# Outer products of the samples' state by one selector matmul, with the decay on ScalarE and half-sized steps

**Trace summary.** How to read it: one execution, slowest core, us unless ns; L and a number is a source line. 1 busy time by engine, 2 the same in 40 slices (tenths; PEclk the granted TensorE clock), 3 DMA queues, 4 the chain that set the end, 5 groups by cost and what they waited for, 6 DMA issues and landing times.

```text
span 1746.8 us, 31085 instructions; the slowest of 8 cores (1719.6 to 1746.8 us)
## 1 busy us (share of the span) xinstructions
PE 1656.3 (95%) x10747; PEld 1043.3 (60%) x10856; DVE 746.1 (43%) x1507; ACT 657.2 (38%) x1187; POOL 406.2 (23%) x588
## 2 busy tenths in 40 slices
PE   6999999999989989899999999999999899999998
PEld 3566666565545556566665666666655456666665
DVE  4432223525445535456363445345344445422225
ACT  3431023274545643323242442332645446410113
POOL 4000000334444314245001001103344443000000
PEclk9999999999999999999999999999999999999999
DMA  9147363342524348696957998862324133253242
GB/s 212 26 96 111 49 103 55 51 76 44 98 33 78 73 94 210 181 252 162 238 170 176 226 261 212 217 188 52 74 66 101 32 71 68 50 103 67 50 85 98
DMA packets 53828, 201.23 MB, mean 115 GB/s; under 512 B 6622, under 2 KB 19038, under 8 KB 43950
## 3 DMA queue, kind: packets, MB, share of 16 engines
q0 software_dynamic: 15840, 103.82, 35.3%
q1 hardware_dynamic: 37694, 95.23, 16.2%
q10 hardware_dynamic: 144, 0.21, 0.1%
HBM read 256.71 MB, written 47.25 MB: 174 GB/s over the span
## 4 chain that ended last, share of the span: by engine, by line
PE 82%; DMA 6%; DVE 4%; ACT 3%; issue 3%; POOL 1%; SPq 0%; DVEq 0%; ACTq 0%; POOLq 0%
PE pb L717 28%; PE pb L730 18%; PE pb L879 6%; PE pb L899 6%; PE pb L890 6%; PE pb L916 5%; DMA U<-sret 3%; PE po L815 2%; PE pb L672 2%; PE psU L823 2%; PE sx L648 1%; PE psU L972 1%; DMA hB<-xP 1%; PE po L962 1%; DMA nrs<-U 1%
## 5 line engine op out<-in xcount | busy, mean ns | idle before, releaser
L717 PE MATMUL pb<-xn,wring 128*128 128x352 bf16 (+2 forms) x4224 | 644.3, 311 | 10.5 <-DVE hC L1404 6.2
L717 PEld LDWEIGHTS pb<-xn,wring 128*128 128x128 bf16 x4224 | 414.3, 98 | 235.7 <-issue 16.6
L730 PE MATMUL pb<-hC,wring 128*128 128x352 bf16 (+2 forms) x2112 | 318.4, 310 | 0.1
L1404 DVE TENSOR_TENSOR hC<-pb,sg 128x352 bf16<-128x352 f32 (+2 forms) x264 | 136.4, 517 | 418.8 <-PE pb L717 358.4
L1111 ACT ACTIVATE sg<-pb 128x352 bf16<-128x352 f32 (+2 forms) x264 | 120.1, 458 | 468.1 <-PE pb L717 466.5
L730 PEld LDWEIGHTS pb<-hC,wring 128*128 128x128 bf16 x2112 | 206.3, 98 | 107.1 <-issue 0.6
L1404 DVE TENSOR_TENSOR hB<-pb,hB 128x352 f32<-128x352 f32 (+2 forms) x168 | 85.5, 516 | 123.4 <-PE pb L730 85.6
L1404 DVE TENSOR_TENSOR hA<-pb,hA 128x352 f32<-128x352 f32 (+1 forms) x168 | 85.4, 515 | 114.9 <-PE pb L730 77.0
L890 PE MATMUL pb<-wring,xn 128*128 128x512 bf16 (+1 forms) x522 | 129.9, 392 | 1.2 <-issue 0.2
L899 PE MATMUL pb<-xn,wring 128*128 128x352 bf16 (+1 forms) x768 | 123.5, 310 | 0.0
L879 PE MATMUL pb<-xn,wring 128*128 128x352 bf16 (+1 forms) x768 | 122.1, 312 | 0.0
(11 more groups left out here) (166 smaller groups left out, 1721.0 us busy)
## 6 DMA issues: line engine op xcount, KB each, us to landing
wring<-w_gu POOLq DMA_DIRECT2D x44, 1024.0 KB, 11.0
U<-sret SPq DMA_DIRECT2D x64, 512.0 KB, 8.4
nrs<-U SPq DMA_DIRECT2D x64, 512.0 KB, 8.2
wring<-w_in POOLq DMA_DIRECT2D x24, 1024.0 KB, 10.1
wring<-w_d POOLq DMA_DIRECT2D x16, 768.0 KB, 11.4
wring<-w_d POOLq DMA_DIRECT2D x16, 640.0 KB, 12.3
wring<-w_out POOLq DMA_DIRECT2D x8, 1024.0 KB, 10.4
hA<-xP SPq DMA_DIRECT2D x2, 1408.0 KB, 23.5
```

The source lines that it names most:

```text
L717: m = h.matmul(p[:, 0:n], lhsT=wv[:, k, o:o + 128], rhs=xn[:, k, c0:c0 + n], start=k == 0, stop=k == 7)
L730: m = h.matmul(p[:, 0:n], lhsT=wv[:, k, o:o + 128], rhs=C.b(hc, hs, c0, n), start=k == 0, stop=k == nk - 1)
L1404: return h.tensor_tensor(out=o, in0=a, in1=b, op=op)
```

**Old kernel.**

| what | value |
|---|---|
| time, median of 3 runs | 1747.99 us |
| the profiled execution's own time | 1748.53 us |
| span of its slowest core (core 6) | 1746.8 us |
| spans of the other cores | 1719.6 to 1744.2 us |
| granted TensorE clock, core 6 | 0.989 |
| busy: TensorE, weight loads | 1656.3 us (95%), 1043.3 us (60%) |
| busy: VectorE, ScalarE, GpSimd | 746.1 us (43%), 657.2 us (38%), 406.2 us (23%) |
| chain that ended last | PE 82%, DMA 6%, VectorE 4%, ScalarE 3% |

**Task.**

```python
def ret_chunk(q, k, v, s0, log_g):
    # q, k (B, C, H, dk); v (B, C, H, dv); s0 (B, H, dk, dv); for samples C = 1
    # S_t = gamma * S_{t-1} + k_t^T v_t ;  o_t = q_t S_t
    ...
    s_new = (jnp.exp(c * log_g)[None, :, None, None] * s0
             + jnp.einsum('bjhd,bjhe->bhde', k * kdec[None, :, :, None], v))
    return o, s_new

def swiglu(x, w_gate, w_up, w_down):
    return (jax.nn.silu(x @ w_gate) * (x @ w_up)) @ w_down

# DEC_BATCH = 128, RET_HEADS = 4, RET_KDIM = 256, RET_VDIM = 512, D_MODEL = 1024, SEQ = 2048
# gamma_h = 1 - 2^(-5-h); new states are an output, new_ret_sample
```

**Change tried.** TensorE no longer forms the outer product. One matmul per sample, with a selector (ones on the sample's row, zeros elsewhere) as its weights, copies the sample's v to all 128 partitions of one bank of `psU`; samples take the two banks in turn. k, transposed, is a scalar for each partition (`ksf`), and VectorE computes v * k + state in one operation for each half of 512 columns. The decay gamma is now applied by ScalarE, in place, also in halves; so is the cast. The masks of k on GpSimd give way to two selectors built once. The loads are issued three samples ahead in place of two, behind the store of the sample, into the same 4 slots.

```diff
+        SEL = [kmask[i][:].rearrange("p a b -> p (a b)").rearrange("p (r m) -> p r m", r=8) for i in range(2)]
+        AT_SCALE, AT_SPREAD, AT_UPDATE, AT_CAST, AT_DOT = (0.0, 0.5), 0.4, (0.7, 0.9), (1.2, 1.7), 2.2
 # TensorE, samples
                         q.wait_ge(*qspread.at(hd))
-                        q.wait_ge(*sstate.at(16 * hd + b))
                         for c in range(2):
+                            q.wait_ge(*sstate.at((16 * hd + b, c)))
                             m = h.matmul(p[:, :], lhsT=qm[:, c, 16 * b:16 * b + 128], rhs=snb[b % 2][:, c, :],
                                          start=b == 0 and c == 0, stop=b == 15 and c == 1)
...
-                        yield base + 1 + 2 * b
-                        key = ('su', 16 * hd + b)
-                        p = state_bank(key)
-                        q.wait_ge(*smask.at(4 * hd + b // 4))
-                        for c in range(2):
-                            m = h.matmul(p[:, c, :], lhsT=kmask[b // 4 % 2][:, b % 4, c * 128:(c + 1) * 128], rhs=vx[hd][:, :], start=True, stop=True)
-                        m.then_inc(*pe_state.up(key))
+                        yield base + AT_SPREAD + 2 * b
+                        u = 16 * hd + b
+                        if u >= 2:
+                            q.wait_ge(*state.at(('su', u - 2, 1)))
...
+                        q.wait_ge(*spread.at(b // 8))
+                        h.matmul(psU[:, u % 2, :], lhsT=SEL[b // 8][:, b % 8, :], rhs=vx[hd][:, :],
+                                 start=True, stop=True).then_inc(*pe_state.up(('su', u)))
                         if b:
-                            yield base + 2 + 2 * b
+                            yield base + AT_DOT - 2 + 2 * b + 0.3
                             dot(b - 1)
 # ScalarE, once for each head (retention of the first half)
-                    h.copy(out=kdS[hd][0:32, :].rearrange("p (c n) -> p c n", c=2), in_=k_ap(0)[0:32]).then_inc(*kdec.up(('me', hd)))
+                    q.wait_ge(*qkrot.at((0, hd, 1, 0)))
+                    h.copy(out=ksf[:, hd, :, :], in_=k2_ap(0, hd, 0, 16)).then_inc(*acon.up(('ksf', hd)))
 # ScalarE, samples
-                        yield base + 2 + 2 * b
-                        q.wait_ge(*state.at(('su', u)))
...
-                        h.copy(out=snb[b % 2], in_=uv(u % 4, 0, 1024).rearrange("p (c e) -> p c e", c=2)).then_inc(*sstate.up(u))
+                        for c in range(2):
+                            yield base + AT_SCALE[c] + 2 * b
+                            q.wait_ge(*s_ld[u % 4].at(u))
+                            uc = uv(u % 4, 512 * c, 512)
+                            h.activation(out=uc, in_=uc, func=ACT.Copy, bias=0.0, scale=gam[hd]).then_inc(*sscaled.up((u, c)))
+                        for c in range(2):
+                            yield base + AT_CAST[c] + 2 * b
+                            q.wait_ge(*state.at(('su', u, c)))
...
+                            h.copy(out=snb[b % 2][:, c, :], in_=uv(u % 4, 512 * c, 512)).then_inc(*sstate.up((u, c)))
 # VectorE, samples
-                        yield base + 1.5 + 2 * b
...
-                        q.wait_ge(*pe_state.at(('su', u)))
-                        q.wait_ge(*s_ld[u % 4].at(u))
-                        stt(tv, tv, gam[hd], psU[:], ALU.mult, ALU.add).then_inc(*state.up(('su', u)))
+                        for c in range(2):
+                            yield base + AT_UPDATE[c] + 2 * b
+                            q.wait_ge(*pe_state.at(('su', u)))
+                            q.wait_ge(*sscaled.at((u, c)))
+                            q.wait_ge(*acon.at(('ksf', hd)))
+                            stt(tv[:, c, :], psU[:, u % 2, :], ksf[:, hd, c, b:b + 1], tv[:, c, :], ALU.mult, ALU.add).then_inc(*state.up(('su', u, c)))
 # GpSimd
-                tt(kmask[m % 2][:], kdS[hd][:].unsqueeze(1).to_broadcast([128, 4, 256]), i16, ALU.mult).then_inc(*smask.up(m))
+                tt(SEL[i], onesb[:].unsqueeze(1).to_broadcast([128, 8, 128]), i16, ALU.mult).then_inc(*spread.up(i))
 # SyncE, samples
                 if h0 == 0:
                     load(0)
                     load(1)
+                    load(2)
...
-                        yield base + 1 + 2 * b
-                        if u + 2 < 64:
-                            load(u + 2)
-                        yield base + 1.8 + 2 * b
-                        q.wait_ge(*state.at(('su', u)))
+                        yield base + 1.1 + 2 * b
+                        q.wait_ge(*state.at(('su', u, 1)))
                         h.dma_start(out=nrs[b, hd], in_=uv(u % 4, 0, 1024)).then_inc(*s_st[u % 4].up(u))
+                        yield base + 1.9 + 2 * b
+                        if u + 3 < 64:
+                            load(u + 3)
```

More of the change, by code:

```diff
@@ L346, in build_program @@
         kmask = [SB("kmask%d" % i, [128, 4, 256], BF16) for i in range(2)]
-        kdS = [SB("kdS%d" % i, [128, 256], BF16) for i in range(4)]
+        ksf = SB("ksf", [128, 4, 2, 16], F32)
         vx = [SB("vx%d" % i, [128, 512], BF16) for i in range(4)]
@@ L376, in build_program @@
         silu, vcopied, gsilu, pcopied = SG("silu"), SG("vcopied"), SG("gsilu"), SG("pcopied")
-        squared, logged, kdec, sbf, normed_o, sstate = SG("squared"), SG("logged"), SG("kdec"), SG("sbf"), SG("normed_o"), SG("sstate")
+        squared, logged, kdec, sbf, normed_o, sstate, sscaled = SG("squared"), SG("logged"), SG("kdec"), SG("sbf"), SG("normed_o"), SG("sstate"), SG("sscaled")
         gnorm, acon = SG("gnorm"), SG("acon")
@@ L382, in build_program @@
         pooled, qspread, vcon, vsteps = SG("pooled"), SG("qspread"), SG("vcon"), SG("vsteps")
-        qkrot, qcross, power, gated, gcon, halos, gstep, doubled, smask = SG("qkrot"), SG("qcross"), SG("power"), SG("gated"), SG("gcon"), SG("halos"), SG("gstep"), SG("doubled"), SG("smask")
+        qkrot, qcross, power, gated, gcon, halos, gstep, doubled, spread = SG("qkrot"), SG("qcross"), SG("power"), SG("gated"), SG("gcon"), SG("halos"), SG("gstep"), SG("doubled"), SG("spread")
         x_in = [SG("x_in%d" % i, 16) for i in range(6)]
@@ L430, in freed @@
             if kind == 'me':
-                return kdec.at(key)
+                return kdec.at(('kdx', key[1]))
             if kind == 'gn':
@@ L565, in q2_ap, with k2_ap @@
             return reg(half, h).bf(0).rearrange("p (k n) -> p k n", k=2)[:, :, c0:c0 + n]
+        def k2_ap(half, h, c0, n):
+            return reg(half, h).bf(1).rearrange("p (k n) -> p k n", k=2)[:, :, c0:c0 + n]
         def v_ap(half, h, t):
@@ L795, in first_state @@
                 if half == 0:
-                    q.wait_ge(*kdec.at(('me', hd)))
+                    q.wait_ge(*kdec.at(('kdx', hd)))
                     v_ready(0, hd, 8)
@@ L800, in first_state @@
                 else:
+                    if hd == 0:
+                        q.wait_ge(*state.at(('su', 63, 1)))
                     q.wait_ge(*r_ld[hd % 2].at(hd))
@@ L966, in samples @@
                     for b in range(16):
-                        yield base + 1 + 2 * b
-                        key = ('su', 16 * hd + b)
-                        p = state_bank(key)
-                        q.wait_ge(*smask.at(4 * hd + b // 4))
-                        for c in range(2):
-                            m = h.matmul(p[:, c, :], lhsT=kmask[b // 4 % 2][:, b % 4, c * 128:(c + 1) * 128], rhs=vx[hd][:, :], start=True, stop=True)
-                        m.then_inc(*pe_state.up(key))
+                        yield base + AT_SPREAD + 2 * b
+                        u = 16 * hd + b
+                        if u >= 2:
+                            q.wait_ge(*state.at(('su', u - 2, 1)))
+                        else:
+                            q.wait_ge(*sbf.at((0, 3, 7)))
+                        q.wait_ge(*spread.at(b // 8))
+                        h.matmul(psU[:, u % 2, :], lhsT=SEL[b // 8][:, b % 8, :], rhs=vx[hd][:, :],
+                                 start=True, stop=True).then_inc(*pe_state.up(('su', u)))
                         if b:
-                            yield base + 2 + 2 * b
+                            yield base + AT_DOT - 2 + 2 * b + 0.3
                             dot(b - 1)
-                    yield base + 33
+                    yield base + 32.5
                     dot(15)
@@ L1298, in samples @@
                     for b in range(16):
-                        yield base + 2 + 2 * b
                         u = 16 * hd + b
-                        q.wait_ge(*state.at(('su', u)))
[L1302 to L1307, removed]
-                        h.copy(out=snb[b % 2], in_=uv(u % 4, 0, 1024).rearrange("p (c e) -> p c e", c=2)).then_inc(*sstate.up(u))
+                        for c in range(2):
[6 more added lines that the diff above has]
+                            q.wait_ge(*state.at(('su', u, c)))
+                            if u == 0:
+                                q.wait_ge(*gated.at((0, 3, 7)))
+                            if b >= 2:
```

(24 more changed lines are left out.)

**Forecast.** TensorE was taken to bound the samples' stage, busy 504.4 of 529 us. From 1748.0 us, less 13.8 for matmuls, less 4 for bank waits, plus 5 for new stops, came 1735 us, range 1722 to 1747.

**Effect.** The kernel now needs 0.56% more time.

The changed kernel takes 1758.34 us (median of 20 runs) beside 1747.97 us for the kernel before: ratio 1.0056, 95% interval 1.0031 to 1.0080. It is slower by some 10 us; 1735 us was forecast.

A forecast was written before the change was run, and what follows sets the result against it.

The forecast's parts named there:

- TensorE's work: Samples' stage: one of two outer-product matmuls per sample goes, 64 at 0.215 us, taking 13.8 us off.
- The bank waits: Samples' stage: TensorE waited 6.3 us for VectorE to free the state bank; alternating banks should save say 4 us.
- I charge 5 us of new stops: Samples' stage: state loads needed earlier, by ScalarE before silu, and the dot following the cast more closely add 5 us.
- the way to the other side: Samples' stage: late loads hold ScalarE and silu, VectorE's 23.8 us of waits reach TensorE whole; less 13.8, about 1758 us.
- the rival's number: About 1758 us for the whole kernel, the time named by the way to the other side.
- ScalarE's added work: Samples' stage: scaling 1024 columns per sample, some 67 us, perhaps 85 us with the halves' overhead; ScalarE still keeps up.

**Why the prediction was wrong.**

**Main cause.** State loads that land late now stop TensorE. With all loads as they are the changed form took 1758.3 us beside 1748.0 us: 10.4 us slower. Then, in both kernels, the large loads of the next half's input x (blocks of 1408 KB) were moved from ahead of the state loads and the state loads were cut to 16 of 1024 columns: the changed form took 1732.2 us and the old form 1744.0 us, 11.7 us faster. All operations on the engines in the samples' stage are the same in both comparisons, so 22 us hang on the loads. The waits of TensorE in the profiled executions (mean of the 8 cores, 600 to 1210 us) say where they arrive: for the FFN's products in hC 19.0 us after the change and 2.9 us before, for hB 9.9 and 1.5 us. Its wait for the weights' loads hardly moved (4.8 and 4.1 us).

**TensorE's work: about the right size, and not all of it arrived.** The prediction took 13.8 us off, 64 matmuls at 0.215 us. With the loads out of the way the changed form was 11.7 us faster; in the profiled executions of that pair TensorE's busy time in the stage was 10.8 us less and its idle time 2.8 us more. In the real kernel the busy time of the stage fell by only 8.6 us (552.9 to 544.3 us, mean of the cores), and its granted clock from 0.991 to 0.975. The sum had no term for the clock. After the stop of 11.15 us, 16 matmuls took 4.36 us in place of 2.55 us, and the slice of 20 us that holds that stop had a mean granted clock of 0.74, between the levels of 1.2 and 2.4 GHz. The Trainium skill, page "TensorE: Matmul & The Clock Gate", section "HAM oscillation — how this bites in real kernels", describes the same pair: a wait for a DMA costs its own length, and the matmuls behind it then start at the low clock; the trace agrees.

**The bank waits: gone, but not shown to be the two banks' work.** The prediction took off 4 us of the 6.3 us in which TensorE waited for VectorE to free the state bank on core 6 (2.6 us on the mean of the cores). After the change none is left on any core. But none was left either when only the decay moved to ScalarE and the old outer products with their banks stayed, as TensorE then stopped elsewhere.

**"I charge 5 us of new stops": the step that failed.** Against the 4 us of bank waits this left 1 us of added idle time in the sum. TensorE's idle time in the stage rose by 23.0 us (18.9 to 41.9 us, mean of the cores). The prediction named the mechanism, late loads that hold ScalarE and the silu behind it, and with the 23.8 us that VectorE had waited for loads as its price came to 1758 us, which is what was measured; but it set this down as the way to the other side, outside its range of 1722 to 1747 us, and took the small charge as the likely case. That the rival's number fits is partly chance: the waits did not stay at 23.8 us but grew to 62.0 us on core 6 (12.5 to 49.8 us on the mean of the cores), of which a part reached TensorE. ScalarE's added work, forecast at 85 us, measured 71.1 us (209.4 to 280.5 us in the stage, mean of the cores), and it cost TensorE little: 2.8 us of idle time stayed between the two forms once the loads were small and x stood apart.

**What makes the loads late for this form.**
- The load is needed earlier. Its first user was VectorE's update at position 1.5 of a sample; now it is ScalarE's scaling at position 0. For the first load ScalarE stood ready at 639.1 us (654.26 less 15.18), VectorE before at 647.2 us (656.53 less 9.37), while the load landed at about 654 and 656 us. That is 8 us less patience; counted from the stage's first matmul on that core (609.3 and 610.9 us) it is 6.4 us.
- "Three ahead" changed nothing in the queue's order. Before, SyncE's order was load u+2, store u, load u+3, store u+1; after, it is store u, load u+3, store u+1, load u+4: the same sequence. With 4 slots a slot must be stored and loaded between the last use and the next one. By the positions that was 8 less the update's 1.2 us and is now 7.1 (from 0.9 to 8.0) less 0.74 us. In F01 a unit is 6608 FFN columns, estimated at 2.8 us by the row of 32 x 352 columns in 4.77 us, so an estimated 21.2 us became 19.1 us, for a store and a load with medians of 8.2 and 8.4 us.
- Moving only the decay to ScalarE, at the early position, in the old kernel cost 1.24% (interval 0.63 to 1.85%); placed 1.2 positions later it cost 0.53% (0.35 to 0.70%). So the early deadline is about half of that part's price, with a wide margin. With the late scaling the stops for hC were back at 4.0 us, but TensorE waited 12.9 us in all for the state bank on the slowest core: a late load finds another way to it.
- Who waits matters less. With the decay on VectorE, just ahead of its update at position 0.7, the changed form took 1756.7 us, the same as with ScalarE within the intervals; TensorE then stopped for the cast ahead of its dot product (13.9 us). As the load was also needed 0.7 positions later there, the run does not separate the two.
- A block of x ahead in the queue. State loads issued behind it landed after 22.6 and 25.2 us, and one cut to 16 columns still after 21.35 us. The Trainium skill, page "DMA: Bandwidth & Descriptors", section "Queues, rings and completion order", says that each DMA engine takes the descriptors of a ring in order; the trace agrees.

The two causes of lateness do not add up: with the x blocks spread out alone the changed form stayed 7.6 us behind the old one, with small state loads alone 1.3 us behind, with both it was 11.7 us ahead. Part of that is the spreading itself, which made ScalarE wait 20.5 us for pieces of x. How much each would bring without such a side effect is open, and so is how much of the loss belongs to the shorter turn of a slot and how much to the earlier need, as no run changed one without the other in the changed form.

**What to carry to other kernels.**

When a step that reads loaded data moves to an earlier point or to another engine, work out again how long a buffer has between its last use and its next one, and compare this with store plus load at their worst (25 us here for a load alone), not at their medians (8 us each). If the old form already shows such waits, up to 9.4 us here, saved engine work can be worth less than the deadline that it moves. To see whether transfers eat a gain, shrink them in both forms, and look in the trace whether the waits really went: here a small load behind a large one was as late as a full one.

**What the runs showed of the hardware.**

A state load of 64 bytes per partition issued on the same queue just behind a 1408 KB load landed after 21.35 us (core 7), against 22.82 us on the same core for one of 512 KB in the same place. How late a load lands there is set by what stands ahead of it more than by its own size. ScalarE's half operation of 512 columns took 614 to 623 ns and a whole one 1045 ns; VectorE's in-place multiplication of 1024 fp32 columns by a constant took 692 ns, where the update with a PSUM operand took 1213 ns for as many. Stops of TensorE of about 11 us cost more than their length: 16 matmuls behind the first took 4.36 us for 2.55 us.
